# Chunk steps spread evenly along the dense units of the second sweep, from the first tile's gates on

### What is the reference?

```python
def layer(x, mem, norm_g, w_in, conv_w, conv_b, dt_bias, a_log, d_skip, ssd_norm_g,
          q_norm_g, k_norm_g, sink, mem_norm_g, w_mem_kv, mq_norm_g, mk_norm_g, w_out):
    hn = rms_norm(x, norm_g)
    proj = hn @ w_in
    xbc, z_ssd, dt_raw, q, k, v, z_att, mq, z_mem = split_cols(proj, IN_SIZES)
    xbc = jax.nn.silu(centred_dwconv(xbc, conv_w, conv_b))
    ...
    y_f = ssd_scan(xs, dt[:, :, 0], A[0], Bm, Cm)
    y_b = ssd_scan(xs[:, ::-1], dt[:, ::-1, 1], A[1], Bm[:, ::-1], Cm[:, ::-1])[:, ::-1]
    y = (y_f + y_b + d_skip[:, None] * xs).reshape(b, T, SSD_WIDTH)
    yg = (y * jax.nn.silu(z_ssd)).reshape(b, T, SSD_GROUPS, SSD_WIDTH // SSD_GROUPS)
    o_ssd = rms_norm(yg, ssd_norm_g.reshape(SSD_GROUPS, SSD_WIDTH // SSD_GROUPS)).reshape(b, T, SSD_WIDTH)
    ...
    o_att = window_attention(q, k, v, sink) * jax.nn.silu(z_att)
    ...
    o_mem = jnp.einsum('bhtm,bmhd->bthd', pm, mv).reshape(b, T, MEM_WIDTH) * jax.nn.silu(z_mem)
    return x + jnp.concatenate([o_ssd, o_att, o_mem], axis=-1) @ w_out
```

### What was edited?

The dense units of all tiles are put into one list of slots. The chunk steps start three slots before the second kind of gate (z3) of the first block, and are spread evenly from there to the end of that list; a step whose operands are made later moves to the first slot after them. The gates are made in the order z2, z3, z0, z1, since the attention steps need theirs first. The output projection of the tile before now stands ahead of q. One output buffer is added (6 for 5) and one gate buffer taken away (5 for 6).

```diff
--- before.py
+++ after.py
@@ -227,13 +227,13 @@
 
         wring = sb("wring", [128, 4, 4096], BF16)
         hnB = sb("hnB", [128, 4, KC, 128], BF16)
-        zs = sb("zs", [128, 6, D], BF16)
+        zs = sb("zs", [128, 5, D], BF16)
         hnL = sb("hnL", [128, KC, 128], BF16)
         qT = sb("qT", [128, 8, 512], BF16)
         mqT = sb("mqT", [128, 6, 512], BF16)
         kT = sb("kT", [128, 12, 128], BF16)
         vaug = sb("vaug", [128, 12, 2, 65], BF16)
-        oT = sb("oT", [128, 5, KC, 128], BF16)
+        oT = sb("oT", [128, 6, KC, 128], BF16)
         rec = sb("rec", [128, 2, REC], BF16)
         dts = sb("dts", [128, 2, 96], F32)
         X = sb("X", [128, 2, 16, 128], BF16)
@@ -450,6 +450,9 @@
             si, ti = BTL[t]
             return [(si, 4 * ti + i) for i in range(4)]
 
+
+        Z_ORDER = (2, 3, 0, 1)
+
         def dense_of(t):
 
             kvs, out = [], []
@@ -458,11 +461,11 @@
                 kvs.append((BTL[t][0], own[BTL[t][0]]))
             kvs += nxt
             out += [[(("kv", 0),) + k for k in kvs[i:i + 2]] for i in range(0, len(kvs), 2)]
-            out += [[(("q", 0),) + k] for k in nxt]
             if t >= 1:
                 out += [[(("o", i),) + k] for i in range(4) for k in blocks_b(t - 1)]
+            out += [[(("q", 0),) + k] for k in nxt]
             out += [[(("mq", 0),) + k] for k in nxt]
-            out += [[(("z", i),) + k] for i in range(4) for k in nxt]
+            out += [[(("z", i),) + k] for i in Z_ORDER for k in nxt]
             return out
 
         STEPS = ("s0", "s1", "otr", "s2", "s3", "s4", "s5", "s6", "s7", "s8", "s9")
@@ -486,21 +489,35 @@
         for kind_ in ("mk", "mv"):
             for si_, mb_ in MEMB:
                 put_slot([((kind_, 0), si_, mb_)], [])
-        for slot_ in dense_of(-1):
-            put_slot(slot_, [])
-        put_slot([], [])
-        plan_b.append(("x0",))
-        for t_ in range(len(BTL)):
-            slots_ = dense_of(t_)
-            keys_ = blocks_b(t_)
-            for c_ in range(4):
-                ob_ = ob_of[keys_[c_]]
-                mine_ = slots_[len(slots_) * c_ // 4:len(slots_) * (c_ + 1) // 4]
-                steps_ = [(s_, ob_ - 1 if s_ == "otr" else ob_) for s_ in STEPS if s_ != "otr" or ob_]
-                if not mine_:
-                    put_slot([], steps_)
-                for i_, units_ in enumerate(mine_):
-                    put_slot(units_, steps_[len(steps_) * i_ // len(mine_):len(steps_) * (i_ + 1) // len(mine_)])
+        dense_ = [slot_ for t_ in range(-1, len(BTL)) for slot_ in dense_of(t_)]
+        slot_of = {unit_: n_ for n_, slot_ in enumerate(dense_) for unit_ in slot_}
+
+        def earliest(step, ob):
+
+            si, ch = CH[ob]
+            if step == "s0":
+                return max([slot_of[("q", 0), si, ch]] + [slot_of[("kv", 0), si, kb] for kb in keys_of(si, ch)]) + 1
+            if step == "s4":
+                return max(slot_of[("mq", 0), si, ch] + 1, slot_of[("z", 2), si, ch])
+            if step == "otr":
+                return slot_of[(("o", 3),) + CH[ob - 6]] if 6 <= ob < len(CH) - 4 else 0
+            gate = {"s3": 2, "s5": 3, "s7": 0, "s8": 1}.get(step)
+            return 0 if gate is None else slot_of[("z", gate), si, ch]
+
+        opens_ = slot_of[("z", Z_ORDER[1]), CH[0][0], CH[0][1]] - 3
+
+        steps_at = {}
+        soonest_ = 0
+        for ob_ in range(len(CH)):
+            steps_ = [(s_, ob_ - 1 if s_ == "otr" else ob_) for s_ in STEPS if s_ != "otr" or ob_]
+            for i_, step_ in enumerate(steps_):
+                even_ = opens_ + (ob_ * len(steps_) + i_) * (len(dense_) - opens_) // (len(CH) * len(steps_))
+                soonest_ = max(soonest_, even_, earliest(*step_))
+                steps_at.setdefault(min(soonest_, len(dense_) - 1), []).append(step_)
+        for n_, slot_ in enumerate(dense_):
+            if n_ == opens_:
+                plan_b.append(("x0",))
+            put_slot(slot_, steps_at.get(n_, []))
         put_slot([], [])
         plan_b += [("on", len(CH) - 1), ("otr", len(CH) - 1)]
         for slot_ in [[(("o", i),) + k] for i in range(4) for k in blocks_b(len(BTL) - 1)]:
@@ -1051,7 +1068,7 @@
 
         def oT_of(ob):
 
-            return hnB[:, ob % 4] if ob >= len(CH) - 4 else oT[:, ob % 5]
+            return hnB[:, ob % 4] if ob >= len(CH) - 4 else oT[:, ob % 6]
 
         def recf(ob):
             return dts[:, ob % 2, :]
@@ -1149,7 +1166,7 @@
                     for n, key in res_of.items():
                         if unit_no[key] == unit_no[u] + 2:
                             sp_res(e, n)
-                    if u[0] == ("z", 3) and unit_ob(u) + 4 < len(CH):
+                    if u[0] == ("z", Z_ORDER[-1]) and unit_ob(u) + 4 < len(CH):
                         e.wait_ge(*p_unit.at(u))
                         sp_hn_back(e, unit_ob(u) + 4)
                     if u[0][0] == "kv" and u[2] == own[u[1]] and u[1] + 1 < nseg:
@@ -1467,9 +1484,9 @@
                 for h in range(2):
                     e.wait_ge(*p_otr.at(ob, h))
                     if ob >= len(CH) - 4:
-                        e.wait_ge(*p_unit.at((("z", 3),) + CH[ob]))
-                    elif ob >= 5:
-                        e.wait_ge(*p_unit.at((("o", 3),) + CH[ob - 5]))
+                        e.wait_ge(*p_unit.at((("z", Z_ORDER[-1]),) + CH[ob]))
+                    elif ob >= 6:
+                        e.wait_ge(*p_unit.at((("o", 3),) + CH[ob - 6]))
                     e.activation(out=oT_of(ob)[:, 8 * h:8 * h + 8, :], in_=pv[:, 8 * h:8 * h + 8, :], func=AF.Copy).then_inc(*T[h]("o", ob))
 
         def act_sweep_b(e):
@@ -1494,9 +1511,9 @@
             if kind == "z":
                 ob = unit_ob(u)
                 e.wait_ge(*a_th.at(u))
-                if ob >= 6:
-                    e.wait_ge(*v_y.at("g", ob - 6, 1))
-                e.scalar_tensor_tensor(out=zs[:, ob % 6, i * 512:(i + 1) * 512], in0=sq[:], scalar=1.0, in1=psum, op0=ALU.add, op1=ALU.mult).then_inc(*Yb("unit", u))
+                if ob >= 5:
+                    e.wait_ge(*v_y.at("g", ob - 5, 1))
+                e.scalar_tensor_tensor(out=zs[:, ob % 5, i * 512:(i + 1) * 512], in0=sq[:], scalar=1.0, in1=psum, op0=ALU.add, op1=ALU.mult).then_inc(*Yb("unit", u))
             elif kind == "o":
                 n = res_no[u]
                 e.wait_ge(*p_unit.at(u))
...
```

More of the change, by code:

```diff
@@ L1583, in dve_pv @@
                 c0 = 1024 + (4 * g + r) * 64
-                ins = e.scalar_tensor_tensor(out=oall[:, c0:c0 + 64], in0=po[:, r, 0:64], scalar=dn[:, r:r + 1], in1=zs[:, ob % 6, c0:c0 + 64],
+                ins = e.scalar_tensor_tensor(out=oall[:, c0:c0 + 64], in0=po[:, r, 0:64], scalar=dn[:, r:r + 1], in1=zs[:, ob % 5, c0:c0 + 64],
                                              op0=ALU.mult, op1=ALU.mult)
@@ L1596, in dve_mpv @@
                 c0 = 1536 + (2 * hp + hh) * 128
-                ins = e.scalar_tensor_tensor(out=oall[:, c0:c0 + 128], in0=po[:, hh, 0:128], scalar=dn[:, hh:hh + 1], in1=zs[:, ob % 6, c0:c0 + 128],
+                ins = e.scalar_tensor_tensor(out=oall[:, c0:c0 + 128], in0=po[:, hh, 0:128], scalar=dn[:, hh:hh + 1], in1=zs[:, ob % 5, c0:c0 + 128],
                                              op0=ALU.mult, op1=ALU.mult)
@@ L1626, in dve_gate @@
                 e.wait_ge(*a_o.at(ob - 1))
-            e.tensor_tensor(out=yg[:, gs_], in0=yo[:], in1=zs[:, ob % 6, gs_], op=ALU.mult).then_inc(*v_y("g", ob, g))
+            e.tensor_tensor(out=yg[:, gs_], in0=yo[:], in1=zs[:, ob % 5, gs_], op=ALU.mult).then_inc(*v_y("g", ob, g))
         def dve_step(e, step, ob):
```

### Where does the old version spend its time?

The page is one execution under the profiler, slowest core; times in us unless marked ns, Lnnn a source line. Parts: engine busy times, 40 slices in busy tenths (PEclk is TensorE's granted clock), DMA queues, the critical chain, the costliest instruction groups (busy, mean ns, idle before and its releaser), DMA issues.

```text
span 3899.9 us, 66154 instructions; the slowest of 8 cores (3847.3 to 3899.9 us)
## 1 busy us (share of the span) xinstructions
PE 3360.4 (86%) x20671; PEld 1718.5 (44%) x21018; DVE 1998.9 (51%) x3498; ACT 1464.5 (38%) x2211; POOL 510.8 (13%) x1109
## 2 busy tenths in 40 slices
PE   3888889998999689258889999999999999999977
PEld 1444445544444345134444444444444444444433
DVE  3244444255545552623565566555555655555562
ACT  3654455655465443121332323233323323232330
POOL 0111111111111000011111020112111111111011
PEclk9998899999999889579899999999999999999989
DMA  7477566245445750544237474746465564747445
GB/s 216 157 178 170 155 200 192 85 170 180 148 144 162 219 175 11 186 153 162 97 135 221 178 210 143 220 148 217 165 197 187 179 198 170 213 157 222 167 152 167
DMA packets 174222, 663.99 MB, mean 170 GB/s; under 512 B 50880, under 2 KB 51392, under 8 KB 123712
## 3 DMA queue, kind: packets, MB, share of 16 engines
q1 hardware_dynamic: 161088, 617.78, 50.1%
q0 software_dynamic: 12800, 41.95, 2.8%
HBM read 507.22 MB, written 152.44 MB: 169 GB/s over the span
## 4 chain that ended last, share of the span: by engine, by line
PE 64%; DVE 13%; DMA 12%; issue 7%; ACT 3%; SPq 1%; DVEq 1%; POOL 0%; another core or an unknown queue 0%; ACTq 0%; POOLq 0%
PE psY L1192 32%; PE psA L680 11%; DMA wb<-bg_out 8%; DVE rec_a L935 3%; PE psA L692 3%; DVE bg_out L921 2%; PE psY L711 2%; PE psY L1190 2%; PE psA L1219 2%; PE psA L1220 2%; DMA res<-x 1%; PE psT L665 1%; DVE Sa L957 1%; PE psT L1300 1%; PE psY L702 1%
## 5 line engine op out<-in xcount | busy, mean ns | idle before, releaser
L1192 PE MATMUL psY<-wring,hnB 128*128 128x512 bf16 x3981 | 936.7, 387 | 16.9 <-DVE kt L1531 5.0
L680 PE MATMUL psA<-hnT,wf 128*128 128x512 bf16 (+1 forms) x3584 | 850.1, 393 | 14.7 <-ACT u L785 13.3
L1192 PEld LDWEIGHTS psY<-wring,hnB 128*128 128x128 bf16 x4096 | 400.4, 100 | 480.1 <-issue 50.4
L1192 PE MATMUL psY<-wring,oT 128*128 128x512 bf16 x2369 | 555.4, 386 | 9.8 <-DVE res L1504 3.3
L680 PEld LDWEIGHTS psA<-hnT,wf 128*128 128x128 bf16 x3584 | 359.1, 102 | 444.7 <-issue 87.5
L1192 PEld LDWEIGHTS psY<-wring,oT 128*128 128x128 bf16 x2432 | 236.5, 99 | 284.3 <-issue 30.4
L1395 ACT ACTIVATE sq<-psY 128x512 f32<-128x512 f32 x160 | 95.6, 597 | 472.0 <-PE psY L1192 442.0
L692 PE MATMUL psA<-u,Dw 128*128 128x512 bf16 x1010 | 259.3, 386 | 10.8 <-ACT cv L794 6.1
L785 ACT ACTIVATE u<-psA 128x512 bf16<-128x512 f32 (+1 forms) x224 | 131.7, 588 | 352.4 <-PE psA L680 351.9
L1499 DVE SCALAR_TENSOR_TENSOR zs<-sq,psY 128x512 bf16<-128x512 f32 x160 | 109.8, 686 | 262.4 <-ACT sq L1395 262.2
L1504 DVE TENSOR_TENSOR res<-psY,res 128x512 f32<-128x512 f32 x160 | 110.2, 689 | 259.6 <-PE psY L1192 201.1
(11 more groups left out here) (156 smaller groups left out, 4404.4 us busy)
## 6 DMA issues: line engine op xcount, KB each, us to landing
wring<-wb SPq DMA_DIRECT2D x215, 1024.0 KB, 7.5
xin<-x SPq DMA_DIRECT2D x80, 1024.0 KB, 6.8
rec<-ck_st SPq DMA_DIRECT2D x40, 1472.0 KB, 11.0
bg_in<-w_big SPq DMA_DIRECT2D x100, 512.0 KB, 5.8
ck_st<-rec_a SPq DMA_DIRECT2D x40, 1088.0 KB, 4.5
res<-x SPq DMA_DIRECT2D x160, 256.0 KB, 6.5
y<-res POOLq DMA_DIRECT2D x160, 256.0 KB, 6.1
wb<-bg_out SPq DMA_DIRECT2D x100, 256.0 KB, 4.6
```

Of the source, the lines that this page charges most:

```text
L680: ins = e.matmul(psA[j % 2][:, 0:n * 128].rearrange("p (s n) -> p s n", n=128), lhsT=wf[:, cb, k, :], rhs=hnT[:, s0:s0 + n, k, :], start=k ...
L1192: ins = e.matmul(psum, lhsT=src[:, k, :], rhs=wring[:, halves[k // 8] % 4, k % 8 * 512:(k % 8 + 1) * 512], start=k == 0, stop=k == KC - 1)
```

### What were the times without the change?

| | |
|---|---|
| median of 3 runs | 3892.97 us (3872.56 to 4156.86) |
| profiled execution, its own time | 3901.46 us |
| its span, slowest core | 3899.9 us (cores: 3847.3 to 3899.9) |
| granted TensorE clock by core | 0.936 to 0.943 |
| TensorE busy | 3360.4 us (86%), 20671 matmuls |
| VectorE busy | 1998.9 us (51%) |
| ScalarE busy | 1464.5 us (38%) |
| GpSimd busy | 510.8 us (13%) |
| chain that ended last | PE 64%, DVE 13%, DMA 12%, issue 7%, ACT 3% |

### What did the forecast say?

The prediction took TensorE to bound the second sweep. From 3893 us, gains of 43 us idle and 13 us clock, less about 7 us for steps and 5 us for buffers, gave about 3850 us, range 3812 to 3888.

### Did it help?

Run time went up by 0.66%.

| | before | after |
|---|---|---|
| ratio after to before, 95% interval | | 1.0066 (1.0048 to 1.0084) |
| lowest of 12 runs | 3869.18 us | 3898.95 us |
| profiled execution, its own time | 3901.46 us | 3901.44 us |
| cores of the profiled execution | 3847.3 to 3899.9 us | 3871.2 to 3899.9 us |

The kernel became 0.7% slower: about 25 us where 43 us less was forecast. The two profiled spans are equal only by accident: the first sweep, which the change does not touch, ended later on the slowest core of before. The medians of all 12 runs (3879.45 and 4011.17 us) hold disturbed runs, in which one die ran at a lower clock, and more of them on the side of after; the ratio leaves them out.

What follows compares the result with a forecast made beforehand.

Steps and rivals of the forecast that it cites:

- The two ends are not hidden, and the change gives that back: Start and end of the second sweep: VectorE's chain per chunk leaves TensorE idle; 43 us of idle and 13 us of clock return.
- In the steady tiles, 7% more steps at 6.3% idle cost 7 us, and tighter buffers 5 us: Steady stretch of 1,600 us: 1.12 steps per slot instead of 1.05 cost about 7 us; tighter buffers about 5 us.
- tighter buffers: Five gate buffers instead of six, and the first tile's gates used as they arrive: a cost of about 5 us.
- The sum: Whole kernel: 43 us of idle and 13 us of clock gained, about 7 and 5 us lost, net -44 us.
- The strongest rival: Steady tiles: steps meet gates and buffers late, idle 6.3% to 12%, adding 91 us, about 3970 us; slower by over 2%: 0.03.
- Most of the idle that the waits name is the transfer of y through VectorE, 33.4 us: Steady stretch: most idle named by TensorE's waits is the transfer of y and off products through VectorE, 33.4 us over 1,600 us.

Runs made afterwards that it cites:

- run 14: Not a label: 14 is us. The run meant: 44 steps per tile, cap of two, lead of 20 slots instead of 10; 3976.86 us against 3863.23 us before.

### Why was the prediction wrong?

**The main cause.** The even rule sets 47 chunk steps against the 44 that a tile's 42 slots of dense units can feed with gates. So the steps catch up with their gates, and from the middle of the second sweep on they are held and then crowded. In tiles 5 to 8 dense units pass with no step behind them (2, 5, 10 and 15 of them) and the tiles take 218 to 235 us instead of 205 to 210: 83.7 us more, of which 41.5 us are idle of TensorE, 30.5 us its lower granted clock, and 11.7 us the work of the steps moved in. The units of the last gate, z1, behind which the held steps stand in bursts of up to 11, bear 78 us of it (164.4 us, 86.4 before). Everything else in the second sweep gave back 57.1 us (67.6 at the end and 9.7 at the start, less 20.2 in tiles 1 to 4). The sum, +26.6 us, is the loss that the runs show, 0.66%.

What shows it: with at most two steps behind a unit but the rate of 47 kept, the idle of tiles 5 to 8 stayed at 88.7 us (89.4 in the change) and the kernel took 1.012 (1.001 to 1.023) of before; the time only moved from the z1 units to the kv units and to the end. With the same limit and 44 steps to each tile, 10 slots ahead of it, nothing is held in the middle tiles, they took 203 us, and the kernel 0.989 of before. With the 44 steps 20 slots ahead, so that they are held in every tile, a tile took 222 to 225 us. In that last run 14 of the 19 us more stand at the kv units, so it shows the cost of held and crowded steps, and not that of the bursts behind z1 apart. No run has held steps that are not crowded afterwards.

Step by step:

- "The two ends are not hidden, and the change gives that back": right, and nearly in size. Idle and lost clock at the two ends were forecast to shrink by 43 and 13 us, 56 in all; they shrank by 32.3 and 15.5 us, 47.8 in all.
- "In the steady tiles, 7% more steps at 6.3% idle cost 7 us, and tighter buffers 5 us": this is the step that failed. The middle lost 47.5 us of idle and 35.7 us of clock, 83 us instead of 12. The price took idle as proportional to the number of steps. Tiles 1 to 4, with 11 steps more and none held, lost 6.0 us of idle and 5.2 us of clock; tiles 5 to 8, with 13 more, lost 41.5 and 30.5 us. The cost came with holding, which the diff alone shows: the even rule against the gates' slots gives a lead that grows by 2.6 slots in each tile, and a maximum over both that lets what was held go at once.
- The sum had no term for the clock in the middle: the granted clock fell from 0.98 to about 0.95 in tiles 5 to 8. In a crowd of 28 us TensorE was busy 18.43 us and the granted clock was 0.78; in the 10 us before it, fully busy, it was 1.00. Inside the crowd it stood at 0.50 for 10.2 us, at 1.00 for the next 6.9 us and then at 0.50 once more for 3.4 us, so after the gaps began the engine ran partly at 1.2 GHz instead of 2.4. The Trainium skill, in "TensorE: Matmul & The Clock Gate", section "A second HAM failure mode: psum-queue depth-cycling", tells of small idle gaps between groups of matmuls that send the clock to and fro between its two levels. This case's trace agrees, with those two falls in the crowd, and with 0.75 over four kv units where TensorE waited on VectorE for its PSUM banks.
- The strongest rival (steps meet their gates, output tiles and buffers so late that the steady idle rises to 12%, 3970 us) was near the mechanism, with the sign turned: the steps came too early for their gates, and were held. Measured were 8.3% idle over the steady part (146.4 of 1764.7 us), 9.8% in its second half. The run that held the steps in every tile had 10.9% (193.7 of 1782.0 us) and took 3976.86 us.
- "Most of the idle that the waits name is the transfer of y through VectorE, 33.4 us": it is the largest entry, but a third of the 95.8 us that the waits of the kernel before from 2050 to 3650 us add up to. The entry that grew most when the steps moved was a smaller one, the scaling of k, here as the kernel before has it:

```profile
PE psY L1190 <- DVE kt L1531: 13.3, 7, 2.5
```

  In tiles 5 to 8 alone it was 7.9 us before, 21.7 us with the change (12.7 and 9.0 us at the two lines of the dense units) and 56.5 us with the steps held in every tile.

**A second effect, which the sum lacked.** It matters which steps stand behind the kv units. These units fill both of their PSUM banks, and VectorE frees a bank only after the steps that stand ahead of it. With nothing held and 44 steps a tile in both, s5 and s6 behind them (the steps 5 slots ahead of the tile) instead of s0 and s1 (10 slots) made the four kv units 16 to 19 us long instead of 13 and a tile 210.0 instead of 203.1 us (mean of seven tiles). The change has this too, since its steps drift past the kv units: they took 64.5 us in tiles 1 to 4 (55.2 before), nearly half of what these tiles lost, and 69.8 us in tiles 5 to 8 (59.8). The Trainium skill, in "Perfetto Trace Analysis", section "Optimization Strategy", says that a gap that comes back again and again on the engine that should be full can mean that PSUM or SBUF has no room for the next tile. Here the trace agrees, as TensorE's waits on the scaling of k, which frees a PSUM bank, come back where the kv units stand, up to 3.8 us long with s5 and s6 behind them, and up to 7.7 us with the steps crowded.

**What is not the cause.** The new order of the units alone measured 1.0028 (0.9981 to 1.0074), with tiles 5 to 8 at 833 us (829 before, 913 in the change) and single tiles at 208 us. The five gate buffers instead of six and the six output buffers instead of five are also in the kernel with 44 steps per tile and a lead of 10 slots, which gained over before. They were not tried alone; but before it writes a gate buffer again, VectorE waits only for a step of its own that stands ahead in its order. No run shows the 5 us that the forecast set for tighter buffers.

**What stays open.** How much of the loss is due to the holding and how much to the crowding after it, since the two came together in every run. Why the middle tiles of the kernel with 44 steps per tile and a lead of 10 slots, at 203 us, are shorter than the 205 to 210 us of before is only partly explained: its waits on the sums of y are 3.0 us in tiles 5 to 8 where they were 15.5 us, and its clock is 0.99, but no run moved that wait alone.

### What carries over to other kernels?

When small steps are spread over a stream of big units that also makes their inputs, spread them at the stream's own rate per period, with a fixed lead; a rate that is a few per cent too high looks even on paper and turns into held and crowded steps once the steps have caught up with the units that feed them. Before running it, list the plan slot by slot and look for slots with nothing and for slots with many; and put light steps behind the units whose output buffer is freed by the engine that also does the steps.

### What did the runs show of the hardware?

Crowding cost TensorE twice, and the second part was not expected in this size. In tiles 5 to 8 of the changed kernel the clock's share of the loss, 30.5 us, was nearly as large as that of the idle time, 41.5 us, though the longest single wait on VectorE there was 4.9 us. With tiles of 203 us the granted clock was 0.99; with the steps held in each tile it was 0.96 to 0.97, for an idle share of 5% and 11%.
